# Delta-rule scan: results copied before squares and scaling, squares taken once for two chunks, outputs transposed a chunk later, and bias lines made among the key units

**Profiler page.** One profiled execution on the slowest core, in us unless ns is written; L12 is line 12 of the kernel. 1 busy time (PEld: TensorE's weight loads), 2 busy tenths in 40 slices (PEclk: granted clock), 3 DMA queues, 4 the chain that ended last, 5 costly groups with the idle time before them and its releaser, 6 DMA issues.

```text
span 2543.7 us, 37110 instructions
## 1 busy us (share of the span) xinstructions
PE 2476.3 (97%) x14337; PEld 2031.9 (80%) x14337; DVE 1516.9 (60%) x2134; ACT 977.8 (38%) x1581; POOL 836.2 (33%) x446
## 2 busy tenths in 40 slices
PE   8999999999999999989999999999999999999999
PEld 6678887888888877866888888888887767788887
DVE  6666755547655975687355866744676477524242
ACT  4566643232224555356242122122256432423232
POOL 3433022544441222234223333232323321354443
PEclk9899888999998999999999999999999999999999
DMA  6212012445441101130122543423321121233222
GB/s 242 84 62 80 3 58 91 149 148 174 141 140 34 59 34 24 58 77 2 42 83 92 165 132 123 134 83 99 125 66 56 36 81 42 83 107 100 99 92 90
DMA packets 78679, 228.48 MB, mean 90 GB/s; under 512 B 21568, under 2 KB 23616, under 8 KB 77898
## 3 DMA queue, kind: packets, MB, share of 16 engines
q1 hardware_dynamic: 65176, 177.12, 21.3%
q10 hardware_dynamic: 13362, 49.40, 5.8%
HBM read 224.37 MB, written 2.12 MB: 89 GB/s over the span
## 4 chain that ended last, share of the span: by engine, by line
PE 84%; DVE 7%; issue 4%; ACT 3%; POOL 2%; DMA 0%; SPq 0%; DVEq 0%; POOLq 0%; ACTq 0%
PE ps L272 22%; PE ps L273 22%; PE ps L274 22%; PE ps L838 3%; PE ps L855 2%; PE ps L872 2%; POOL w_lo L2872 1%; DVE rstd L737 1%; PE ps L443 1%; PE ps L353 1%; PE ps L354 1%; PE ps L355 1%; PE ps L462 1%; DVE small L935 1%; ACT probs L905 1%
## 5 line engine op out<-in xcount | busy, mean ns | idle before, releaser
L2872 POOL TENSOR_TENSOR w_lo<-ring,w_hi 128x1024 fp32r<-128x1024 f32 x288 | 703.0, 2441 | 1175.0 <-ACT w_hi L265 671.9
L272 PE MATMUL ps<-act_hi,w_hi 128*128 128x512 f32 x2280 | 842.8, 370 | 4.9 <-DVE act_lo_mixer L571 2.1
L274 PE MATMUL ps<-act_hi,w_lo 128*128 128x512 f32 x2280 | 829.4, 364 | 0.0
L273 PE MATMUL ps<-act_lo_ffn,w_hi 128*128 128x512 f32 (+1 forms) x1408 | 513.4, 365 | 0.0
L272 PEld LDWEIGHTS ps<-act_hi,w_hi 128*128 128x128 f32 x2280 | 429.5, 188 | 93.2 <-issue 15.8
L274 PEld LDWEIGHTS ps<-act_hi,w_lo 128*128 128x128 f32 x2280 | 428.5, 188 | 71.8
L265 ACT CAST w_hi<-ring 128x1024 fp32r<-128x1024 f32 (+1 forms) x167 | 172.6, 1034 | 666.5 <-PE ps L274 610.6
L1251 ACT CAST w_hi<-ring 128x1024 fp32r<-128x1024 f32 (+1 forms) x132 | 137.5, 1043 | 458.1 <-PE ps L274 458.1
L1143 DVE SCALAR_TENSOR_TENSOR ada_place<-ada_place 128x1024 f32<-128x1024 f32 x180 | 284.0, 1578 | 24.9 <-DMA ada_place<-in_w_ada 10.5
L273 PEld LDWEIGHTS ps<-act_lo_ffn,w_hi 128*128 128x128 f32 x1408 | 265.4, 188 | 41.1
L272 PE MATMUL ps<-hidden_hi,w_hi 128*128 128x512 f32 x704 | 256.7, 365 | 1.8 <-DVE hidden_lo L1334 1.5
(11 more groups left out here) (415 smaller groups left out, 3433.1 us busy)
## 6 DMA issues: line engine op xcount, KB each, us to landing
ring<-in_w_ffn SPq DMA_DIRECT2D x204, 512.0 KB, 3.3
ada_place<-in_w_ada ACTq DMA_DIRECT2D x90, 512.0 KB, 4.3
ring<-in_w_gdn SPq DMA_DIRECT2D x16, 512.0 KB, 3.3
ring<-in_w_hy SPq DMA_DIRECT2D x12, 512.0 KB, 3.3
ring<-in_w_dil_qk SPq DMA_DIRECT2D x8, 512.0 KB, 8.8
ring<-in_w_out SPq DMA_DIRECT2D x8, 512.0 KB, 3.3
ring<-in_w_diff_qk SPq DMA_DIRECT2D x8, 512.0 KB, 3.3
ring<-in_w_na_qk SPq DMA_DIRECT2D x8, 512.0 KB, 3.3
```

Of the source, the lines that this page charges most:

```text
L272: pe.matmul(out, w[0], x[0], start=start, stop=False)
L273: pe.matmul(out, w[0], x[1], start=False, stop=False)
L274: return pe.matmul(out, w[1], x[0], start=False, stop=stop)
L2872: pool.tensor_tensor(k.w_lo[:, a % SPLITS, :], k.ring[:, a % SLOTS, :], k.w_hi[:, a % SPLITS, :].bitcast(F32), ALU.subtract).then_inc(k.lo ...
```

**Timings so far.**

| what | before |
| --- | --- |
| median of 3 runs | 2539.35 us (2531.22 to 2539.46) |
| profiled execution, its own time | 2545.45 us |
| its span | 2543.7 us |
| mean granted clock of TensorE | 0.98 of full |
| PE busy | 2476.3 us (97%) |
| DVE busy | 1516.9 us (60%) |
| ACT busy | 977.8 us (38%) |
| POOL busy | 836.2 us (33%) |
| chain that ended last | PE 84%, DVE 7%, issue 4%, ACT 3%, POOL 2% |

**Reference program.**

```python
def chunk_gated_delta_rule(q, k, v, g, beta):      # 8 chunks of 64 tokens, 4 heads of 128
    ...
    def step(state, inp):
        u_i, w_i, attn_i, qd_i, kd_i, ge_i = inp
        v_new = u_i - jnp.einsum('bhck,bhkv->bhcv', w_i, state)
        o_i = (jnp.einsum('bhck,bhkv->bhcv', qd_i, state)
               + jnp.einsum('bhij,bhjv->bhiv', attn_i, v_new))
        state = state * ge_i[..., None, None] + jnp.einsum('bhck,bhcv->bhkv', kd_i, v_new)
        return state, o_i
    s0 = jnp.zeros((Bn, H, Dk, Dv), q.dtype)
    _, o = lax.scan(step, s0, (u, w, attn, q_dec, k_dec, g_end))
    ...

def gated_deltanet(...):
    ...
    o = chunk_gated_delta_rule(q, k, v, g, beta)
    o = o * lax.rsqrt(jnp.mean(o * o, axis=-1, keepdims=True) + RMS_EPS) * onorm_g.astype(f32)
    o = o * jax.nn.silu(heads(gate).astype(f32))
    ...

def dilated_band(q, k, v, rel_bias, window, dilation):
    ...
    bias_steps = rel_bias[t5_causal_bucket(jnp.arange(w + 1) * dilation)]
    bias = jnp.moveaxis(bias_steps[jnp.clip(rel, 0, w)], -1, 0).astype(jnp.float32)
    logits = jnp.einsum('bhrnqd,bhrnkd->bhrnqk', qb, kb) * Dh ** -0.5 + bias[None, :, None, None]
```

**Patch.** The bias lines are made behind key unit 4, in banks 1 and 3, and VectorE copies them behind its copy of that unit; the values wait for six emptied banks and these copies. In the scan ScalarE copies a chunk's results first. Squares are taken at odd chunks over both chunks of a pair (all 128 partitions), at chunk 6 for itself, and at chunk 7 from the bank. A pair is scaled behind the copies and squares of the following even chunk. TensorE transposes pairs 0 and 1 at chunks 4 and 6, pair 2 after the last chunk and pair 3 after the first two blocks of w_out; pairs 2 and 3 go to banks 6 and 7, and VectorE multiplies by the gates in two halves of 256 tokens in place of 384 and 128.

```diff
--- before.py
+++ after.py
@@ -1837,19 +1837,27 @@
     last.then_inc(k.sem("norm_spread"), 1)
 
 
-def dil_project_tensor(k, pe):
-    dense_tensor(k, pe, "w_dil_qk", 8, k.h_hi, k.lo1, (S,), k.sem("dil_project_evac"),
-                 behind=lambda j: first_spread(k, pe) if j == 2 else None)
-
-    pe.wait_ge(k.sem("dil_project_evac"), 8)
-    pe.wait_ge(k.sem("first_kept"), 2)
+def dil_lines_tensor(k, pe):
     pe.wait_ge(k.sem("dil_tables"), 48)
     hot, rel, logs = k.big[0:BUCKETS, 10240:10240 + LINE], k.big[0:BUCKETS, 10880:10888], k.big[0:1, 10888:10888 + LINE]
-    for off, n, b in ((0, 512, 6), (512, LINE - 512, 7)):
+    for off, n, b in ((0, 512, 1), (512, LINE - 512, 3)):
         pe.matmul(k.ps[0:8, b * 512:b * 512 + n], rel, hot[:, off:off + n], start=True, stop=False)
         last = pe.matmul(k.ps[0:8, b * 512:b * 512 + n], k.consts[0:1, CCOL["ones"][0]:CCOL["ones"][0] + 8],
                          logs[:, off:off + n], start=False, stop=True)
     last.then_inc(k.sem("dil_lines"), 1)
+
+
+def dil_project_tensor(k, pe):
+
+    def behind(j):
+        if j == 2:
+            first_spread(k, pe)
+        if j == 4:
+            dil_lines_tensor(k, pe)
+
+    dense_tensor(k, pe, "w_dil_qk", 8, k.h_hi, k.lo1, (S,), k.sem("dil_project_evac"), behind=behind)
+    pe.wait_ge(k.sem("dil_project_evac"), 6)
+    pe.wait_ge(k.sem("dil_lines_kept"), 2)
     for u in range(4):
         values_unit(k, pe, "w_dil_v", k.lo1, 4, HALF, u, 4)
 
@@ -1905,13 +1913,14 @@
         else:
             ins = v.eng.tensor_tensor(key[:, j - 4, :], src, first_rstd(k), ALU.mult)
         ins.then_inc(k.sem("dil_project_evac"), 1)
+        if j == 4:
+            v.eng.wait_ge(k.sem("dil_lines"), 1)
+            for off, n, b in ((0, 512, 1), (512, LINE - 512, 3)):
+                v.eng.tensor_scalar(k.big[0:8, 11528 + off:11528 + off + n], k.bank(b, n)[0:8], -1.0, None, ALU.mult)\
+                    .then_inc(k.sem("dil_lines_kept"), 1)
+            v.eng.wait_ge(k.sem("dil_lines_kept"), 2)
         if 2 <= j < 7:
             first_row(k, v, j - 1)
-    v.eng.wait_ge(k.sem("dil_project_evac"), 8)
-    v.eng.wait_ge(k.sem("dil_lines"), 1)
-    v.eng.tensor_scalar(k.big[0:8, 11528:11528 + LINE], k.ps[0:8, 6 * 512:6 * 512 + LINE], -1.0, None, ALU.mult)\
-        .then_inc(k.sem("dil_lines_kept"), 1)
-    v.eng.wait_ge(k.sem("dil_lines_kept"), 1)
     v.eng.wait_ge(k.sem("first_kept"), 2)
     link(v, v.eng.scalar_tensor_tensor(k.small[:, 116:117], k.small[:, 115:116], -LAM_INIT, k.small[:, 114:115],
                                       ALU.add, ALU.subtract))
@@ -1940,8 +1949,9 @@
     s.eng.activation(k.small[:, 114:116], k.bank(7, 2, 8), ACT.Exp).then_inc(k.sem("first_kept"), 1)
     for j in range(2, 8):
         split_ahead(k, s, FIRST["w_dil_qk"] + j + 1 + SPLITS)
-    s.eng.wait_ge(k.sem("dil_lines_kept"), 1)
-    s.eng.dma_start(k.dram["lines"].ap(), k.big[0:8, 11528:11528 + LINE]).then_inc(k.sem("dil_lines_out"), 16)
+        if j == 5:
+            s.eng.wait_ge(k.sem("dil_lines_kept"), 2)
+            s.eng.dma_start(k.dram["lines"].ap(), k.big[0:8, 11528:11528 + LINE]).then_inc(k.sem("dil_lines_out"), 16)
     for u in range(3):
         split_ahead(k, s, FIRST["w_dil_v"] + u + 1 + SPLITS)
         for t in (2 * u, 2 * u + 1):
@@ -2374,6 +2384,11 @@
     return HALVES[1 - n % 2]
 
 
+def gdn_out_late(k, h):
+
+    return k.bank(6 + h // 2, 2 * P, 2 * P * (h % 2))
+
+
 def gdn_scan_tensor(k, pe, begun):
 
     m = gdn_views(k)
@@ -2389,7 +2404,8 @@
 
     def turned(h, b):
         pe.wait_ge(k.sem("gdn_out_scaled"), GH * b + h + 1)
-        return pe.transpose(k.bank(h, P, P * ((b + 1) % PAIRS)), m["out_tok"][:, 4 * h + b, :], k.const("ident"))
+        place = k.bank(h, P, P * (1 + b)) if b < 2 else gdn_out_late(k, h)[:, P * (b - 2):P * (b - 1)]
+        return pe.transpose(place, m["out_tok"][:, 4 * h + b, :], k.const("ident"))
 
     pe.wait_ge(k.sem("apply_kept"), GH)
     for h in range(GH):
@@ -2400,8 +2416,8 @@
     for n in range(1, LAST + 1):
         for h in range(GH):
             pe.wait_ge(k.sem("scan_left"), GH * (n - 1) + h + 1)
-            if n % 2 and n > 1:
-                turned(h, (n - 3) // 2)
+            if n in (4, 6):
+                turned(h, (n - 4) // 2)
             pe.wait_ge(k.sem("scan_state"), GH * (n - 1) + h + 1)
             pe.matmul(k.bank(h, P), m["wq"][h][:, n * P:(n + 1) * P], m["state"][:, h, :], start=True, stop=False,
                       skip_group_check=True).then_inc(k.sem("scan_read"), 1)
@@ -2411,10 +2427,11 @@
                 added(n, h)
         for h in range(GH):
             mixed(n, h)
+    for h in range(GH):
+        turned(h, 2)
     begun(slice(0, 2))
     for h in range(GH):
-        pe.wait_ge(k.sem("gdn_out_gated"), h + 1)
-        turned(h, PAIRS - 1).then_inc(k.sem("gdn_out_turned"), 1)
+        turned(h, 3).then_inc(k.sem("gdn_out_turned"), 1)
     begun(slice(2, 4))
     begun(slice(4, DT))
 
@@ -2426,10 +2443,6 @@
 def gdn_scan_scalar(k, s):
     m = gdn_views(k)
     out = m["out_tok"]
-
-    def square(n, h, src):
-        i = 4 * h + n // 2
-        return s.eng.activation(k.sq[far(n), 1, h * P:(h + 1) * P], src, ACT.Square, accum_out=k.small[far(n), 48 + i:49 + i])
 
     def root(b):
         s.eng.activation(gdn_out_columns(k, 16, b), gdn_out_columns(k, 48, b), ACT.Sqrt, bias=k.eps, scale=1.0 / P)\
@@ -2442,26 +2455,30 @@
             s.eng.activation(out[:, i, :], out[:, i, :], ACT.Copy, scale=k.small[:, 32 + i:33 + i]).then_inc(k.sem("gdn_out_scaled"), 1)
 
     for n in range(LAST + 1):
-        if n % 2 == 0 and n:
-            scaled((n - 2) // 2)
         for h in range(GH):
             src = k.ps[far(n), h * 512:h * 512 + P]
             s.eng.wait_ge(k.sem("scan_mixed"), GH * n + h + 1)
             if n < LAST:
                 s.eng.copy(out[far(n), 4 * h + n // 2, :], src).then_inc(k.sem("scan_left"), 1)
             else:
-                square(n, h, src).then_inc(k.sem("gdn_out_squares"), 1)
+                i = 4 * h + n // 2
+                s.eng.activation(k.sq[far(n), 1, h * P:(h + 1) * P], src, ACT.Square, accum_out=k.small[far(n), 48 + i:49 + i])\
+                    .then_inc(k.sem("gdn_out_squares"), 1)
         if n == 0:
             mix_split_scalar(k, s, "mix1", S, MIX1_ORDER[2:4])
-        if n < LAST:
+        if n == LAST - 1 or n % 2 and n < LAST:
+            s.eng.wait_ge(k.sem("scan_left"), GH * (n + 1))
             for h in range(GH):
-                s.eng.wait_ge(k.sem("scan_left"), GH * n + h + 1)
-                ins = square(n, h, out[far(n), 4 * h + n // 2, :])
+                i = 4 * h + n // 2
+                at = far(n) if n == LAST - 1 else slice(0, P)
+                ins = s.eng.activation(k.sq[at, 1, h * P:(h + 1) * P], out[at, i, :], ACT.Square, accum_out=k.small[at, 48 + i:49 + i])
             link(s, ins)
-        else:
+        if n == LAST:
             s.eng.wait_ge(k.sem("gdn_out_squares"), GH)
         if n % 2:
             root(n // 2)
+        elif n:
+            scaled((n - 2) // 2)
         if 1 <= n <= GH:
             gate = m["qkvg"][:, 11 + n, :]
             link(s, s.eng.activation(gate, gate, ACT.Copy, scale=k.par("onorm")))
@@ -2507,13 +2524,16 @@
         link(v, v.eng.tensor_copy(m["out_tok"][far(LAST), 4 * h + PAIRS - 1, :], k.ps[far(LAST), h * 512:h * 512 + P]))
     invert(PAIRS - 1)
     halves = lambda ap: ap.rearrange("p (b e n) -> p b e n", e=2, n=CHUNK)
+    half = 2 * P
     for h in range(GH):
-        v.eng.tensor_tensor(halves(k.mix[:, 4 + h, 0:S - P]), halves(gate(h)[:, 0:S - P]), halves(k.bank(h, S - P, P))[:, :, ::-1, :],
+        v.eng.tensor_tensor(halves(k.mix[:, 4 + h, 0:half]), halves(gate(h)[:, 0:half]), halves(k.bank(h, half, P))[:, :, ::-1, :],
                             ALU.mult).then_inc(k.sem("gdn_out_gated"), 1)
     for h in range(GH):
-        v.eng.wait_ge(k.sem("gdn_out_turned"), h + 1)
-        v.eng.tensor_tensor(halves(k.mix[:, 4 + h, S - P:S]), halves(gate(h)[:, S - P:S]), halves(k.bank(h, P))[:, :, ::-1, :],
+        v.eng.wait_ge(k.sem("gdn_out_turned"), 2 * (h // 2) + 2)
+        v.eng.tensor_tensor(halves(k.mix[:, 4 + h, half:S]), halves(gate(h)[:, half:S]), halves(gdn_out_late(k, h))[:, :, ::-1, :],
                             ALU.mult).then_inc(k.sem("gdn_out_normed"), 1)
+        if h == 0:
+            v.eng.wait_ge(k.sem("gdn_out_gated"), GH)
         v.eng.wait_ge(k.sem("gdn_out_normed"), h + 1)
         if h:
             mix_split_vector(k, v, "mix1", S, (3 + h,), 3 + h)
```

**Outcome.** Run time stayed within half a per cent, down by 0.32%.

| what | before | after |
| --- | --- | --- |
| median of 20 runs | 2534.05 us (2522.68 to 2549.41) | 2527.3 us (2520.9 to 2530.55) |
| ratio after to before | 1 | 0.9968, 95% interval 0.9953 to 0.9982 |
| span of the profiled execution | 2543.7 us | 2526.2 us |

The kernel became faster by 0.32% (8.1 us of 2534.05 us by the ratio, 6.75 us by the medians), inside the range, but by about half of the 15 us that 2524 us meant against 2539.35 us. It also became steadier: the times after lie within 9.7 us, those before within 26.7 us.

A forecast was written before the change was run, and what follows sets the result against it. The prediction took TensorE to bound both places, its clock falling behind each wait. Bias lines 4.7 us and scan 12 us made 17 us at best, less because earlier runs differ: 2524 us, range 2514 to 2536.

The forecast's parts named there:

- The lines' gap goes, and the half clock behind it: Bias lines: moved among the key units they save about 2.4 us of gap and 2.4 us of clock, 4.7 us.
- Copies first removes the idle 1.00 us at chunk 2, and ScalarE's 3.2 us a chunk makes no new wait: Scan: copies ahead of the 1.28 us scaling end TensorE's 1.00 us idle; ScalarE's work at chunks 1 and 3 just fits.
- The scan gives 12 us, because its last five chunks ran at half clock: Scan: at full clock five chunks take 16 us instead of 29.0, transposes about 1.4 us; w_out begins 12 us earlier.
- 2 us of 17: Whole kernel: 17 us at best, less because earlier runs differ by 8 us and may not all pay for the slow scan.
- Three in ten that the clock falls all the same, and then 6.7 us: Scan: if the clock falls despite the change, it gives only about 2 us, 6.7 us in all; chance three in ten.

**Why the prediction was only half right.**

Forecast were 2524 us, some 15 us under the 2539.35 us known then; measured were 2527.3 us against 2534.05 us, ratio 0.9968 (0.9953 to 0.9982). The direction and the range held, the size of the gain was half of the forecast. The main cause of the measured gain is that TensorE no longer waits in two places, and loses no clock behind these waits. The stage with the bias lines took 50.76 us in both traces of the kernel before and 46.60 us after, 4.16 us less. Of these only 1.00 us is the gap: in one trace with the lines in their old place (the kernel before, with only the scaling moved in the scan) the clock stayed at 1.00 behind them and the stage took 47.60 us. The other 3.16 us is half clock, which three of the four traces with the old place show. The scan, at full clock, took 25.50 us in two traces with the old one and 23.04 us in two with the new one: 2.46 us, which is the 2.37 us that TensorE had idled ahead of chunks 3, 5 and 7, for copies that stood behind the scaling of a pair. Together that is 6.6 us in an execution that loses the clock at the lines and keeps it in the scan, against 6.75 us between the medians of 20 runs each. The changed scan alone made the kernel 0.9981 of the time before, the lines alone 0.9993 (0.9977 to 1.0009, so the lines' gain rests on the traces and not on that timing).

Point by point:

- "The lines' gap goes, and the half clock behind it", 4.7 us: both went, and in the traced execution it was 4.16 us, so the term was nearly right there. That the clock falls behind this gap each time was wrong (1.00 us and not 4.16 where it held). The lines were priced at 1.5 us, half of their old span, and take 2.3 us. The mistake was to hold the whole old span for a time at half clock: its first products took 0.43 us a pass at a clock of 1.00, as they do among the key units. A product's price goes by the columns that stream through: with 8 columns kept, a pass of 512 took 0.43 us and one of 128 took 0.11 us. The Trainium skill says in "TensorE: Matmul & The Clock Gate", section "Step-by-step: what each phase is for", that throughput is as many cycles as columns are fed in. The trace agrees in proportion; the Trainium skill's cycles at 2.4 GHz would be an estimated 0.21 us for 512 columns, half of what such a float32 pass took.
- "Copies first removes the idle 1.00 us at chunk 2, and ScalarE's 3.2 us a chunk makes no new wait": that came out for the change as a whole. After it TensorE has one idle time left in the scan, 0.50 us at the end, which it had before (0.47 us). Copying first would not have done it alone: with the transposes left at chunks 3 and 5 TensorE waited 0.87 us twice for the scaling. The idle times at chunks 5 and 7, 0.88 and 0.49 us at full clock, could not be seen in a trace whose later chunks ran at half clock, because the slower TensorE hid them.
- "The scan gives 12 us, because its last five chunks ran at half clock": this is the step that failed. It was true of the traced execution (36.48 us there, 23.04 us after) and not of the usual one. The premise behind it, that the clock falls each time TensorE waits, does not hold. A second trace of the unchanged kernel had the same idle 1.00 us and kept full clock; its scan took 25.50 us and its span was 2532.4 us, not 2543.7. The trace with only the lines moved shows the same 25.50 us. The traced execution of 2545.45 us was slower than 18 of the 20 timed ones, and than all three known at the time; the forecast allowed for that, but with 2 us of 17. Of 66 timed executions of the kernel before, 17 took over 2538 us; of 32 with the changed scan (20 of the changed kernel, 12 with the scan alone) none took over 2532.1 us. If about a quarter of executions lose 11 us, the mean gains some 2.8 us from it, not 11. With 3.4 us for the lines (1.00 us always, 3.16 us in three of four) and 2.5 us of waits in the scan that makes an estimated 8.7 us, where the ratio says 8.1 (4.6 to 11.9) us. The estimate rests on four traces for the lines, and counts every execution over 2538 us as one whose clock fell in the scan, which only the traced one shows.
- "Three in ten that the clock falls all the same, and then 6.7 us": the figure came out, as two misses cancelled (4.16 us for 4.7 at the lines, 2.46 us for 2 in the scan), and the reason did not. The doubt was placed on the kernel after; it belonged to the kernel before, whose own median of three runs, 2539.35 us, was 5 us above that of 20.

Whether the clock fell went with how long TensorE waited, and with chance. With three waits of 2.16 us in the scan (scaling put behind squares and copies, the rest as before) the clock was at half at the end of each, and all six executions took over 2541 us. With waits of at most 1 us it fell in some: with scaling put ahead of the copies again four of 12 executions took 2538 us, with the transposes put back to chunks 3 and 5 two of 12 took over 2542 us, although both kept full clock in their traces, whose executions took 2522.91 and 2527.09 us. The mean granted clock of these six slow executions was 0.980 to 0.983, that of the others 0.987 to 0.990; where it fell in them no trace shows. The Trainium skill, in "TensorE: Matmul & The Clock Gate", section "What's actually happening", says that the clock has two levels and that the number of products run at the lower one at a kernel's start varies from run to run with the phase of a free-running observation. That is told of the start; in the middle of this kernel two traces differ by 10.98 us in the scan, at 0.51 in one and 1.00 in the other for the same instructions.

Two of the three steps of the scan's change are shown to be needed. With the scaling ahead of the copies again TensorE idles 1.85 us in all, with the transposes at chunks 3 and 5 again 1.74 us, and with only the scaling moved, every chunk still squared and the transposes early, the kernel is 0.55% slower. Fewer squares shorten the wait where the transposes are early, 0.87 us each in place of 2.16; whether they are needed where the transposes are late was not measured.

Open: why, once fallen, the clock stayed at half for 27 us in the first trace, with TensorE busy 27.58 of 27.7 us, while it came back within 3 us in the kernel with the longer waits. Nor was the lines' gain isolated by timing; other stretches at half clock, common to all these kernels, change from one execution to the next and hide it. The trace with only the lines moved has a span of 2526.6 us, the changed kernel 2526.2 us, though the changed kernel's scan is 2.46 us shorter: from 80 to 110 us the granted clock was 0.94 in the first and 0.89 in the second, from 240 to 290 us 1.00 and 0.97.

**What to carry to other kernels.**

A half-clock stretch in one trace may be a price paid only in some executions: weigh it by how often it occurs, from a second trace or from the spread of the times, and check first where the traced execution stands among them. Here the waits of TensorE in a chain of small products cost their own 2.4 us in the traces at full clock and 11 us more in one, so removing them paid in the median and in the spread. Where an engine serves such a chain, put first what the next step waits for, and move its other users (here the transposes) far enough back that they never wait for the rest.

**What the runs showed of the hardware.**

- The same instructions behind the same idle 1.00 us ran at a granted clock of 0.51 for 27.7 us in one execution and at 1.00 in another.
- Behind the same idle 0.85 to 0.86 us ahead of the bias lines the clock fell in three traces (stage 50.74 to 50.76 us) and stayed at 1.00 in a fourth (47.60 us).
- Half clock hid later waits: at half clock TensorE idled once for 1.00 us in the scan, at full clock 1.00, 0.88 and 0.49 us.
- Products with 8 kept columns and 1 or 32 rows take 0.43 us a pass of 512 float32 columns at full clock. Four of them and four short ones among the key units, 2.3 us in all, did not bring the clock down: 1.00 in the stretches on both sides.
